# One ring of four PSUM banks, in place of two rings of two, in the attention stage of a hybrid block

## The chip, the cores and the metric
The kernel runs on one core of a Trainium2 chip. The metric is the time of one execution on the device, in microseconds (us). Three runs of the kernel before took 3366.46 us in the median, 3362.8 us at least and 3375.06 us at most.

## The reference
One transformer-like layer over a sequence of 2048 positions of 1024 numbers, all float32. A normalised copy of x is projected to 3096 columns; three groups of mixers (retention, a short gated convolution, native sparse attention) make 1024 columns of them; an output projection and a feed-forward part with a squared relu follow. The part that the change touches is the sparse attention, cut here to what matters:

```python
p_cmp = masked_softmax(einsum(q, k_cmp), cmp_mask)        # compressed branch, 127 windows
o_cmp = p_cmp @ v_cmp
imp   = einsum(p_cmp, overlap)                            # importance of 32 blocks of 64 keys
sel   = top_k(imp + forced, 8)
o_slc = masked_softmax(q @ k[sel], mask) @ v[sel]         # selected branch
o_win = masked_softmax(q @ k[last 256], mask) @ v         # window branch
o     = g0 * o_cmp + g1 * o_slc + g2 * o_win
masked_softmax(s) = exp(s - max(s)) * mask / sum
```

There are 8 query heads in 2 groups of 4 (a group shares keys and values), and heads of 64 numbers.

## The kernel before
The kernel has three stages one after the other, each a block of its own: the projection (`projection_phase`), the mixers (`mixers_phase`), and the output projection with the feed-forward part (`tail_phase`). Only the mixers stage is touched.

The mixers stage takes the sequence in 16 tiles of 128 positions. Attention works on 32 units u: tile i = u // 2 and group g = u % 2. A `Plan` writes one list of steps for the whole stage, and each engine walks the same list from its start to its end and does its own part of each step, in that order. So nothing on an engine overtakes anything ahead of it in the list. Waits between engines are semaphores that count finished steps. The list is made by `merge`, which interleaves two lists in proportion to their lengths; no costs or due times enter it.

The steps that matter here, with TensorE (PE) first:
- `maximum` (u, branch, fill): PE multiplies one head's queries by up to 512 keys into one PSUM bank, positions on the partitions (L1380 and L1386 for the window, L1393 and L1397 for the selected branch); VectorE (DVE) reduces the bank to a row maximum (L1196). After a branch's last fill DVE makes `neg_max` (L1062). Window: 4 fills in a unit; selected: 4 heads x (i // 4 + 1) parts. 448 in all.
- `row` (u, branch): PE turns `neg_max` into a row of a PSUM bank (L1411), and ScalarE (ACT) copies it into the queries' array (L1028). 64 in all.
- `scores` (u, branch, j): PE multiplies the keys of tile j by the four heads' queries, keys on the partitions, into a bank (L1434, L1436, L1439 for a mask; L1423 for the compressed branch), and ACT takes the exponential, or a copy for the compressed branch, into `probs`, a ring of 6 (L1039, L1037). 394 in all.
- `values` (u, branch, j): PE multiplies the probabilities by the values (L1464; L1460 compressed). It waits for ACT's read of the same `scores` step.
- `post` (u, CMP): eleven small DVE instructions from the compressed branch's result to the selected blocks (L1224 to L1247). `lift` and `turn`: ACT copies an accumulated result out (L1021), and PE turns it (L1472). `prep` pieces: work for the tile two ahead, spread over the list: on DVE among others `gates` (L1124 to L1127), `normalise k` and `normalise q` (L1138 to L1147), on PE the fills L1333 to L1351, on ACT squares and copies; `gates` comes in the units with even number.

PSUM has 8 banks. Before: two for `row` and `scores` together (`score_ps`), two for `maximum` (`maxima_ps`), two for the selected branch's accumulation, one (`front_ps`) and one (`prep_ps`) for the rest. The n-th user of `score_ps` waits until ACT has read the user n - 2 (`score_read`), and the n-th maximum until DVE has read the maximum n - 2 (`maxima_read`). The waits stand ahead of PE's first matmul of the step, so everything behind it on PE waits too.

A typical part of the list, behind the window's row of unit 16: scores (14, selected, 5), maximum (15, selected, (1, 1)), values (16, compressed), values (14, selected, 4), post (16, compressed), maximum (15, selected, (2, 0)), fill kz, scores (14, selected, 6), scores (16, window, 6), normalise k, maximum (15, selected, (2, 1)), values (14, selected, 5), scores (16, window, 7), values (16, window, 6), scores (16, window, 8), scores (14, selected, 7), maximum (15, selected, (3, 0)). The DVE part of `gates` stands between maximum (1, 1) and `post`.

Of the kernel before, what the change touches and what calls it, by code (L numbers as in the profile page):

```python
# [25 lines left out]
ACT = mybir.ActivationFunctionType  # L26
# [5 lines left out]
P = 128  # L32
BANK = 512
# [348 lines left out]
HPG = 4  # L382
# [14 lines left out]
PR = 6  # L397
# [26 lines left out]


CMP, SLC, WIN = 0, 1, 2
NBLKS = 32
VCOLS = {CMP: HEAD + NBLKS, WIN: VROWS, SLC: VROWS}

# [24 lines left out]
class Plan:  # L454
# [14 lines left out]
    def __init__(self, tiles):  # L469
        units = tiles * GROUPS  # L470
        first = self.front(0) + self.select(0) + self.front(1) + self.selected_maxima(0)
        self.steps = self.opening() + merge(first, self.prep(1))
        for u in range(units):
            i, g = divmod(u, GROUPS)
            own = [("scores", u, SLC, 0)]
            for j in range(1, i + 1):
                own += [("scores", u, SLC, j), ("values", u, SLC, j - 1)]
            ahead = []
            if u + 2 < units:
                pieces = self.prep(i + 2) if i + 2 < tiles else []  # L480
                half = len(pieces) // GROUPS
                ahead = merge(self.front(u + 2), pieces[g * half:(g + 1) * half])

            self.steps += own[:1]
            if u >= 1:
                self.steps.append(("turn", u - 1, SLC))
            if u + 1 < units:
                self.steps += self.select(u + 1)
                ahead = merge(self.selected_maxima(u + 1), ahead)
            if u >= 1:  # L490
                self.steps.append(("post", u - 1, SLC))
            self.steps += own[1:5] + merge(own[5:] + [("values", u, SLC, i), ("lift", u, SLC)], ahead)
        self.steps += [("turn", units - 1, SLC), ("post", units - 1, SLC)]

        self.scores_n = {}
        self.maxima_n = {}
        self.probs_n = {}
        self.values_n = {}
        for s in self.steps:
            if s[0] == "row":  # L500
                self.scores_n[s[1], s[2], "row"] = len(self.scores_n)
            elif s[0] == "scores":
                self.scores_n[s[1:]] = len(self.scores_n)
                self.probs_n[s[1:]] = len(self.probs_n)
            elif s[0] == "maximum":
                self.maxima_n[s[1:]] = len(self.maxima_n)
            elif s[0] == "values":
                self.values_n[s[1:]] = len(self.values_n)
        self.probs_by = list(self.probs_n)

    @staticmethod
    def opening():
# [45 lines left out]
def mixers_phase(nc, z, early, conv_w, q_gain, k_gain, tables, consts, probs, cmp_k, cmp_v, mixed_out):  # L558
# [22 lines left out]
    plan = Plan(NT)  # L581
# [6 lines left out]
    with ExitStack() as stack:  # L588
        m = Space(nc, stack, "mix")
# [76 lines left out]
        chosen = m.sb("chosen", [P, NBLK])  # L666
        selection = m.sb("selection", [P, P])

        score_ps = [m.ps(f"score{b}", [P, BANK]) for b in range(2)]
        maxima_ps = [m.ps(f"maxima{b}", [P, BANK]) for b in range(2)]  # L670
        selected_ps = [m.ps(f"selected{b}", [P, BANK]) for b in range(2)]
        front_ps = m.ps("front", [P, BANK])
        prep_ps = m.ps("prep", [P, BANK])

        turn_banks = score_ps + maxima_ps + selected_ps
        kc = weighted[:, 0:2, :]
        cmp_sq = weighted[:, 2:4, :]

# [53 lines left out]
        score_read = m.sem("score_read")  # L732
        maxima_sum = m.sem("maxima_sum")
        maxima_read = m.sem("maxima_read")
# [184 lines left out]
        def _(act):  # L919
# [4 lines left out]
            for step in plan.steps:  # L924
                kind, u = step[0], step[1]
                if kind == "cmp":
                    piece = step[2]
                    if piece.startswith("turn"):
                        q = int(piece[5:])
                        j, t0 = divmod(4 * q, NT)  # L930
                        bank = turn_banks[q % len(turn_banks)]
# [5 lines left out]
                    elif piece.startswith("first"):  # L937
                        j = int(piece[6:])
# [11 lines left out]
                elif kind == "prep":  # L950
                    i, piece = step[1:]
                    b, qr = i % 2, i % QR
# [31 lines left out]
                    elif piece == "read k":  # L984
# [3 lines left out]
                        bank = prep_ps[:, :].rearrange("p (k g c) -> p k g c", k=2, g=GROUPS)  # L988
                        s, w = slice(i * P, (i + 1) * P), slice(i % WR * P, (i % WR + 1) * P)
# [4 lines left out]
                    elif piece in ("read q0", "read q1"):  # L994
# [4 lines left out]
                        bank = prep_ps[:, :].rearrange("p (h c) -> p h c", h=HPG)  # L999
                        g = FILLS.index(name) - FILLS.index("q0")  # L1000
                        h = slice(g * HPG, (g + 1) * HPG)
# [3 lines left out]
                elif kind == "weights":  # L1005

                    act.wait_ge(cmp_max_ready, u + 1)
                    if u >= 1:
                        act.wait_ge(score_sum, plan.scores_n[u - 1, CMP, 0] + 1)
                        act.wait_ge(front_read, 2 * u - 1)  # L1010
                    for h in range(HPG):
                        exp = nc.scalar.activation(cmp_weights[:, h, :], front_ps[:, h * P:(h + 1) * P], ACT.Exp,
                                                   bias=neg_max[:, CMP, h:h + 1], accum_out=cmp_sum[:, h:h + 1])
                    exp.then_inc(cmp_weighted, 1)
                elif kind == "lift":
                    branch = step[2]
                    last_use(act, u, branch)
                    if u >= 1:
                        act.wait_ge(turn_sum[branch], u)
                    bank = selected_ps[u % 2] if branch == SLC else front_ps  # L1020
                    nc.scalar.copy(lifted[branch][0:VROWS, :], bank[0:VROWS, :]).then_inc(lift_done[branch], 1)  # L1021
                elif kind == "row":
                    branch = step[2]
                    n = plan.scores_n[u, branch, "row"]
                    qr, g = u // GROUPS % QR, u % GROUPS
                    q = qa_s if branch == SLC else qa_w
                    act.wait_ge(score_sum, n + 1)
                    nc.scalar.copy(q[MAX_ROW:MAX_ROW + 1, qr, g * HPG:(g + 1) * HPG, :],  # L1028
                                   score_ps[n % 2][0:1, :].rearrange("p (h c) -> p h c", h=HPG))\
                        .then_inc(score_read, 1)  # L1030
                elif kind == "scores":
                    n, p = plan.scores_n[step[1:]], plan.probs_n[step[1:]]
                    act.wait_ge(score_sum, n + 1)
                    if p >= PR:
                        act.wait_ge(probs_used, plan.values_n[plan.probs_by[p - PR]] + 1)
                    if step[2] == CMP:
                        ins = nc.scalar.copy(probs[:, p % PR, :], score_ps[n % 2][:, :])  # L1037
                    else:
                        ins = nc.scalar.activation(probs[:, p % PR, :], score_ps[n % 2][:, :], ACT.Exp)  # L1039
                    ins.then_inc(score_read, 1)  # L1040

        @block.vector
        def _(dve):
# [21 lines left out]
            for step in plan.steps:  # L1065
                kind, u = step[0], step[1]
                if kind == "cmp":
# [4 lines left out]
                    elif piece.startswith("turn"):  # L1072
                        q = int(piece[5:])
                        j, t0 = divmod(4 * q, NT)
                        bank = turn_banks[q % len(turn_banks)]
# [37 lines left out]
                elif kind == "prep":  # L1113
                    i, piece = step[1:]
                    b, qr = i % 2, i % QR
# [48 lines left out]
                    elif piece == "read output":  # L1164
                        dve.wait_ge(prep_sum, fill_n(i, "output") + 1)
                        bank = prep_ps[:, :].rearrange("p (two h d) -> p two h d", two=2, h=RET_HEADS)
# [21 lines left out]
                elif kind == "maximum":  # L1188
                    branch, (h, c) = step[2:]
                    i = u // GROUPS  # L1190
                    n = plan.maxima_n[u, branch, (h, c)]
                    bank = maxima_ps[n % 2]
                    dve.wait_ge(maxima_sum, n + 1)
                    keys = (len(plan.key_tiles(u, branch)) if branch == WIN else min(4, i + 1 - 4 * c)) * P
                    dst = top[:, WIN, h:h + 1] if branch == WIN else part_max[:, h, c:c + 1]
# [13 lines left out]
                elif kind == "post":  # L1209
                    branch = step[2]  # L1210
# [53 lines left out]

        @block.tensor
        def _(pe):
            pe.wait_ge(cleared, 1)
            pe.wait_ge(ident_in, 16)

            for step in plan.steps:  # L1270
                kind, u = step[0], step[1]
                i, g = divmod(u, GROUPS)
                qr = i % QR
                if kind == "cmp":
                    piece = step[2]
                    if piece == "bias":
                        for j in range(KINDS):
                            at = BANK - KINDS + j
                            for h in range(GROUPS):
                                for l in range(PAIRS):  # L1280
                                    mm = nc.tensor.matmul(prep_ps[h * HEAD:(h + 1) * HEAD, at:at + 1], w1[:, j, l, :],
                                                          cmp_pe[:, j, l:l + 1], start=l == 0, stop=l == PAIRS - 1)
                        mm.then_inc(bias_sum, 1)
                    elif piece.startswith("turn"):
                        q = int(piece[5:])
                        j, t0 = divmod(4 * q, NT)
# [82 lines left out]
                elif kind == "maximum":  # L1369
                    branch, (h, c) = step[2:]  # L1370
                    n = plan.maxima_n[u, branch, (h, c)]
                    bank = maxima_ps[n % 2]
                    if n >= 2:
                        pe.wait_ge(maxima_read, n - 1)
                    if branch == WIN:

                        slots = sorted(j % WR for j in plan.key_tiles(u, WIN))
# [25 lines left out]
                    nc.tensor.transpose(front_ps[:, BANK - P:], selection[:, :], ident[:, :]).then_inc(select_sum, 1)  # L1403
                elif kind == "row":
                    branch = step[2]
                    n = plan.scores_n[u, branch, "row"]
                    if n >= 2:
                        pe.wait_ge(score_read, n - 1)
                    pe.wait_ge(max_ready[branch], u + 1)
                    for h in range(HPG):  # L1410
                        mm = nc.tensor.transpose(score_ps[n % 2][0:1, h * P:(h + 1) * P],  # L1411
                                                 neg_max[:, branch, h:h + 1], ident[:, :])
                    mm.then_inc(score_sum, 1)
                elif kind == "scores":
                    branch, j = step[2:]
                    n = plan.scores_n[u, branch, j]
                    bank = score_ps[n % 2]
                    if n >= 2:
                        pe.wait_ge(score_read, n - 1)
                    if branch == CMP:  # L1420
                        pe.wait_ge(cmp_weighted, u + 1)
                        for h in range(HPG):
# [595 lines left out]
```

## Time and profile before

| | |
|---|---|
| median of three runs | 3366.46 us |
| profiled execution | 3370.5 us |
| its span, first to last instruction | 3368.7 us |
| mean granted TensorE clock | 0.967 |
| mixers stage, about | 600 to 1713 us of the span |
| PE busy over the span | 94% |

The profile is of one execution. A matmul's shown duration holds its way through the array, and two of them overlap, so a PE that is busy is not a PE at its peak: what a stage loses is read from idle time and from the distance of starts. PEld is the load of the stationary operand, which runs beside the matmul ahead of it.

### The profile page before, as it was taken

The numbers are of one execution on the slowest core, as the hardware profiler recorded it, in microseconds if no ns is written. First come the engines' busy times: TensorE is split into PE (matmuls) and PEld (weight loads), VectorE is DVE, ScalarE is ACT, GpSimd is POOL, SyncE is SP. The second block draws the span as 40 slices with busy tenths as digits, with TensorE's granted clock in tenths as the row PEclk, the third lists the DMA queues.
The fourth block names the chain that finished last, engine by engine and source line by source line (L and its number), as shares of the span: only waits on it lengthen the run. The fifth ranks groups of instructions, "written<-read, shape, count | busy, mean of one in ns | idle before, by whom it ended". The sixth has DMA issues, their size and how long they took to land. (4 is left out here: it accounts for less than half of the span.)

```text
span 3368.7 us, 42734 instructions
## 1 busy us (share of the span) xinstructions
PE 3177.6 (94%) x15498; PEld 2486.4 (74%) x15498; DVE 1475.2 (44%) x2725; ACT 1028.5 (31%) x1668; POOL 1124.9 (33%) x619
## 2 busy tenths in 40 slices
PE   7999999678889999999968999999999999999999
PEld 7999999554555555555547888888887888878887
DVE  3113111456566666666524333453335433354333
ACT  3012000234444444444323222232223322332221
POOL 3212210334242332231024444344443544444442
PEclk9999999678899999999988999999999999999999
DMA  5233221301010100010032333233332333223331
GB/s 177 97 112 99 99 96 48 110 28 65 33 65 33 65 33 33 33 39 7 7 126 89 108 115 112 75 121 122 125 106 75 125 125 125 87 94 119 100 100 62
DMA packets 159646, 285.71 MB, mean 85 GB/s; under 512 B 15007, under 2 KB 122271, under 8 KB 157468
## 3 DMA queue, kind: packets, MB, share of 16 engines
q1 hardware_dynamic: 151324, 271.51, 23.7%
q10 hardware_dynamic: 8192, 12.48, 1.2%
q8 instruction: 81, 1.33, 0.2%
q14 instruction: 49, 0.40, 0.0%
HBM read 241.81 MB, written 42.14 MB: 84 GB/s over the span
## 5 line engine op out<-in xcount | busy, mean ns | idle before, releaser
L1643 POOL TENSOR_TENSOR tail_down_lo<-tail_down_raw,tail_down_hi 128x2048 fp32r<-128x2048 f32 x80 | 368.9, 4611 | 875.3 <-ACT tail_down_hi L1690 875.3
L1790 DVE TENSOR_TENSOR tail_y<-tail_acc,tail_y 128x512 f32<-128x512 f32 x640 | 433.4, 689 | 275.7 <-PE tail_acc L1891 268.9
L1865 PE MATMUL tail_up<-tail_hT_hi,tail_up_hi 128*128 128x512 f32 x1024 | 399.9, 391 | 2.5 <-DVE tail_hT_lo L1814 2.5
L1891 PE MATMUL tail_acc<-tail_down_hi,tail_f_hi 128*128 128x512 f32 x1024 | 400.8, 391 | 0.1
L1865 PE MATMUL tail_up<-tail_hT_lo,tail_up_hi 128*128 128x512 f32 x1024 | 399.4, 390 | 0.0
L1865 PE MATMUL tail_up<-tail_hT_hi,tail_up_lo 128*128 128x512 f32 x1024 | 399.4, 390 | 0.0
L1891 PE MATMUL tail_acc<-tail_down_lo,tail_f_hi 128*128 128x512 f32 x1024 | 398.6, 389 | 0.0
L1891 PE MATMUL tail_acc<-tail_down_hi,tail_f_lo 128*128 128x512 f32 x1024 | 398.5, 389 | 0.0
L1777 DVE TENSOR_TENSOR tail_f<-tail_relu 128x512 f32<-128x512 f32 x128 | 123.9, 969 | 622.1 <-ACT tail_relu L1698 622.1
L328 PE MATMUL proj_acc<-proj_w_hi,proj_hT_hi 128*128 128x344 f32 x1152 | 370.4, 322 | 10.1 <-issue 9.5
L328 PE MATMUL proj_acc<-proj_w_hi,proj_hT_lo 128*128 128x344 f32 x1152 | 368.3, 320 | 0.0
L328 PE MATMUL proj_acc<-proj_w_lo,proj_hT_hi 128*128 128x344 f32 x1152 | 368.1, 320 | 0.0
L1690 ACT CAST tail_down_hi<-tail_down_raw 128x2048 fp32r<-128x2048 f32 x80 | 153.2, 1915 | 596.3 <-PE tail_acc L1891 488.6
L1039 ACT ACTIVATE keys_probs<-mix_score 128x512 f32<-128x512 f32 x362 | 214.9, 598 | 385.0 <-PE mix_score L1436 281.6
L1638 POOL TENSOR_TENSOR tail_up_lo<-tail_up_raw,tail_up_hi 128x2048 fp32r<-128x2048 f32 x64 | 319.4, 4990 | 29.9 <-ACT tail_up_hi L1685 29.9
L1464 PE MATMUL mix_selected<-keys_probs,keys_v_s 128*66 128x512 f32 x544 | 287.2, 610 | 0.0
L268 DVE COPY proj_z_out<-proj_acc 128x344 f32<-128x344 f32 x144 | 74.3, 516 | 423.5 <-PE proj_acc L328 423.5
L1196 DVE TENSOR_REDUCE mix_part_max<-mix_maxima 128x1 f32<-128x512 f32 (+3 forms) x320 | 192.4, 608 | 150.0 <-PE mix_maxima L1393 75.5
L328 PEld LDWEIGHTS proj_acc<-proj_w_hi,proj_hT_hi 128*128 128x128 f32 x1152 | 217.4, 189 | 11.0 <-issue 9.9
L1865 PEld LDWEIGHTS tail_up<-tail_hT_hi,tail_up_hi 128*128 128x128 f32 x1024 | 192.9, 188 | 43.2 <-DVE tail_hT_lo L1814 3.4
L1865 PEld LDWEIGHTS tail_up<-tail_hT_lo,tail_up_hi 128*128 128x128 f32 x1024 | 192.8, 188 | 40.2
L1865 PEld LDWEIGHTS tail_up<-tail_hT_hi,tail_up_lo 128*128 128x128 f32 x1024 | 193.0, 188 | 40.0
(251 smaller groups left out, 5307.5 us busy)
## 6 DMA issues: line engine op xcount, KB each, us to landing
tail_up_raw<-in_w_up SPq DMA_DIRECT2D x64, 1024.0 KB, 5.3
tail_down_raw<-in_w_down SPq DMA_DIRECT2D x64, 1024.0 KB, 4.9
proj_w_raw<-in_w_in SPq DMA_DIRECT2D x18, 1376.0 KB, 6.3
z_scratch<-proj_z_out SPq DMA_DIRECT2D x144, 172.0 KB, 1.8
mix_z<-z_scratch SPq DMA_DIRECT2D x16, 1548.0 KB, 6.8
tail_down_raw<-in_w_out SPq DMA_DIRECT2D x16, 1024.0 KB, 4.9
proj_x_tile<-in_x ACTq DMA_DIRECT2D x16, 512.0 KB, 4.1
mixed_scratch<-mix_mixed SPq DMA_DIRECT2D x16, 512.0 KB, 3.0
```

Source lines behind the costliest of these rows:

```text
L268: nc.vector.tensor_copy(z_out[:, s, :], acc[s][:, 0:BW]).then_inc(copied, 1)
L328: mm = nc.tensor.matmul(acc[s][:, 0:BW], a[:, k, rows], w[:, u, k, :], start=k == 0 and a is h_hi and w is w_hi, stop=k == KT - 1 and w is ...
L1039: ins = nc.scalar.activation(probs[:, p % PR, :], score_ps[n % 2][:, :], ACT.Exp)
L1196: nc.vector.tensor_reduce(dst, bank[:, 0:keys], AX_X, ALU.max).then_inc(maxima_read, 1)
L1464: mm = nc.tensor.matmul(bank[0:VROWS, :], v, probs[:, p % PR, :], start=j == tiles[0], stop=j == tiles[-1])
L1638: nc.gpsimd.tensor_tensor(up_lo[:, b, :, :], up_raw[:, :, :], up_hi[:, b, :, :].bitcast(F32), ALU.subtract).then_inc(up_lo_done, 1)
L1643: nc.gpsimd.tensor_tensor(dn_lo[:, b, :, :], dn_raw[:, :, :], dn_hi[:, b, :, :].bitcast(F32), ALU.subtract).then_inc(dn_lo_done, 1)
L1690: nc.scalar.copy(dn_hi[:, b, :, :], dn_raw[:, :, :]).then_inc(dn_hi_done, 1)
L1777: nc.vector.tensor_tensor(f[:, t % 2, :], relu[:, t % 2, :], relu[:, t % 2, :], ALU.mult).then_inc(f_done, 1)
L1790: nc.vector.tensor_tensor(y[:, yb, tt, cols], acc[i % AR][:, :], y[:, yb, tt, cols], ALU.add).then_inc(added, 1)
L1865: mm = nc.tensor.matmul(up_ps[t % 2][:, :], w[:, b, k, cols], h[:, k, :], start=k == 0 and w is up_hi and h is h_hi, stop=k == KT - 1 and ...
L1891: mm = nc.tensor.matmul(acc[i % AR][:, :], a[:, first + k, tt * P:(tt + 1) * P], w[:, b, k, c * BANK:(c + 1) * BANK], start=k == 0 and a i ...
```

## The change
The two rings become one of `SCORE_BANKS` = 4 banks. The plan walks its steps once and gives a bank to each `row`, `scores` and `maximum` step in turn, and notes which step used this bank before, the fourth user back, of whichever kind. PE waits for the read of that one. Readers and writers take the bank from the plan. The number and order of steps, of matmuls and of reads stay the same, and so does the number of banks.

```diff
+        self.bank = {}
+        self.bank_before = {}
+        users = []
+        for s in self.steps:
+            if s[0] in ("row", "scores", "maximum"):
+                self.bank[s] = len(users) % SCORE_BANKS
+                self.bank_before[s] = users[-SCORE_BANKS] if len(users) >= SCORE_BANKS else None
+                n = (self.scores_n[s[1], s[2], "row"] if s[0] == "row" else
+                     self.scores_n[s[1:]] if s[0] == "scores" else self.maxima_n[s[1:]])
+                users.append(("maxima" if s[0] == "maximum" else "scores", n))
...
-        score_ps = [m.ps(f"score{b}", [P, BANK]) for b in range(2)]
-        maxima_ps = [m.ps(f"maxima{b}", [P, BANK]) for b in range(2)]
+        score_ps = [m.ps(f"score{b}", [P, BANK]) for b in range(SCORE_BANKS)]
...
+            def bank_read(step):
+
+                if plan.bank_before[step] is not None:
+                    kind, n = plan.bank_before[step]
+                    pe.wait_ge(maxima_read if kind == "maxima" else score_read, n + 1)
...
-                    bank = maxima_ps[n % 2]
-                    if n >= 2:
-                        pe.wait_ge(maxima_read, n - 1)
+                    bank = score_ps[plan.bank[step]]
+                    bank_read(step)
...
-                    n = plan.scores_n[u, branch, j]
-                    bank = score_ps[n % 2]
-                    if n >= 2:
-                        pe.wait_ge(score_read, n - 1)
+                    bank = score_ps[plan.bank[step]]
+                    bank_read(step)
```

## Rows read from the trace of the kernel before
**Rows 1.** The page: PE's busy tenths and granted clock in 40 slices
```profile
PE   7999999678889999999968999999999999999999
...
PEclk9999999678899999999988999999999999999999
```
**Rows 2.** Windows: length, busy us of PE, PEld, DVE, ACT, POOL; clock
```profile
660.00:1048.00 388.00, 320.67 (x1534) 199.72 (x1532) 230.06 (x589) 158.00 (x388) 134.40 (x173) 0.84 0.13 47
1048.00:1713.00 665.00, 631.47 (x2871) 353.12 (x2870) 399.06 (x917) 301.14 (x663) 143.34 (x182) 1.00 0.09 32
```
**Rows 3.** Waits of PE's weight loads, then of PE: us in total, times, longest
```profile
PEld mix_score L1434 <- ACT mix_qa_s L1028: 31.5, 32, 2.1
...
PEld mix_maxima L1380 <- DVE mix_top L1196: 22.9, 42, 1.1
...
PEld mix_maxima L1393 <- DVE mix_part_max L1196: 13.1, 28, 1.9
...
PEld mix_maxima L1380 <- DVE mix_part_max L1196: 12.3, 18, 0.8
...
PEld mix_score L1434 <- ACT keys_probs L1039: 8.7, 25, 0.6
...
PE mix_maxima L1380 <- DVE mix_top L1196: 5.1, 12, 0.7
```
**Rows 4.** Timeline of PEld: first and last stop of a maximum
```profile
707.52 0.19 PEld L1393 LDWEIGHTS mix_maxima<-keys_ka_s,mix_qa_s 96*128 96x128 f32 x1 [0.33 <-DVE mix_part_max L1196]
...
1630.00 0.18 PEld L1380 LDWEIGHTS mix_maxima<-keys_ka_w,mix_qb 64*128 64x128 f32 x1 [0.38 <-DVE mix_top L1196]
```
**Rows 5.** Timeline of DVE and PE, window maxima of unit 16
```profile
1110.81 0.54 DVE L1196 TENSOR_REDUCE mix_top<-mix_maxima 128x1 f32<-128x384 f32 x1
1111.69 0.56 DVE L1196 TENSOR_REDUCE mix_top<-mix_maxima 128x1 f32<-128x384 f32 x1 [0.34 <-PE mix_maxima L1386]
...
1110.94 0.49 PE L1380 MATMUL mix_maxima<-keys_ka_w,mix_qb 64*128 64x128 f32 x2 [0.57 <-DVE mix_part_max L1196]
```
**Rows 6.** Timeline of DVE and PE, selected maxima beside unit 16's window
```profile
1118.83 0.69 DVE L1196 TENSOR_REDUCE mix_part_max<-mix_maxima 128x1 f32<-128x512 f32 x1 [1.55 <-PE mix_maxima L1397]
...
1120.36 1.75 DVE L1126 RECIPROCAL mix_swish<-mix_swish 128x256 f32<-128x256 f32 x1
...
1126.21 0.69 DVE L1196 TENSOR_REDUCE mix_part_max<-mix_maxima 128x1 f32<-128x512 f32 x1
...
1123.02 0.80 PE L1434 MATMUL mix_score<-mix_qa_w,keys_ka_w 97*128 97x512 f32 x1
...
1124.91 1.04 PE L1464 MATMUL mix_front<-keys_probs,keys_v_w 128*66 128x512 f32 x2 [0.85 <-ACT keys_probs L1039]
...
1127.02 0.59 PE L1393 MATMUL mix_maxima<-keys_ka_s,mix_qa_s 96*128 96x512 f32 x1
```
**Rows 7.** Timeline of DVE and PE, the same place for unit 19
```profile
1221.15 1.29 DVE L1196 TENSOR_REDUCE mix_part_max<-mix_maxima 128x1 f32<-128x512 f32 x2
...
1221.77 0.39 PE L1434 MATMUL mix_score<-mix_qa_w,keys_ka_w 97*128 97x512 f32 x1
```
**Rows 8.** Timeline: first and last step whose new wait would stop PE
```profile
782.95 0.42 DVE L1196 TENSOR_REDUCE mix_part_max<-mix_maxima 128x1 f32<-128x256 f32 x1
783.33 0.78 PE L1434 MATMUL mix_score<-mix_qa_w,keys_ka_w 97*128 97x512 f32 x1
...
1564.28 1.28 DVE L1196 TENSOR_REDUCE mix_part_max<-mix_maxima 128x1 f32<-128x512 f32 x2
1564.62 0.60 PE L1411 MATMUL mix_score<-keys_ident,mix_neg_max 128*1 128x128 f32 x4
```
**Rows 9.** Windows of 3 to 4 us around stops
```profile
1041.00:1045.00 4.00, 2.57 (x15) 1.20 (x13) 2.30 (x8) 2.30 (x5) 1.30 (x3) 0.98 0.00 0
1045.00:1048.00 3.00, 3.00 (x12) 1.85 (x10) 1.49 (x5) 1.29 (x3) 2.92 (x5) 0.50 0.01 3
```

More of the change, by code:

```diff
@@ L426 @@
 CMP, SLC, WIN = 0, 1, 2
+SCORE_BANKS = 4
 NBLKS = 32
@@ L673, in mixers_phase @@
         prep_ps = m.ps("prep", [P, BANK])
-        turn_banks = score_ps + maxima_ps + selected_ps
+        turn_banks = score_ps + selected_ps
         kc = weighted[:, 0:2, :]
@@ L1028, in _ @@
                     nc.scalar.copy(q[MAX_ROW:MAX_ROW + 1, qr, g * HPG:(g + 1) * HPG, :],
-                                   score_ps[n % 2][0:1, :].rearrange("p (h c) -> p h c", h=HPG))\
+                                   score_ps[plan.bank[step]][0:1, :].rearrange("p (h c) -> p h c", h=HPG))\
                         .then_inc(score_read, 1)
@@ L1036, in _ @@
                     if step[2] == CMP:
-                        ins = nc.scalar.copy(probs[:, p % PR, :], score_ps[n % 2][:, :])
+                        ins = nc.scalar.copy(probs[:, p % PR, :], score_ps[plan.bank[step]][:, :])
                     else:
-                        ins = nc.scalar.activation(probs[:, p % PR, :], score_ps[n % 2][:, :], ACT.Exp)
+                        ins = nc.scalar.activation(probs[:, p % PR, :], score_ps[plan.bank[step]][:, :], ACT.Exp)
                     ins.then_inc(score_read, 1)
@@ L1371, in _ @@
                     n = plan.maxima_n[u, branch, (h, c)]
-                    bank = maxima_ps[n % 2]
-                    if n >= 2:
-                        pe.wait_ge(maxima_read, n - 1)
+                    bank = score_ps[plan.bank[step]]
+                    bank_read(step)
                     if branch == WIN:
@@ L1405, in _ @@
                     branch = step[2]
-                    n = plan.scores_n[u, branch, "row"]
-                    if n >= 2:
-                        pe.wait_ge(score_read, n - 1)
+                    bank_read(step)
                     pe.wait_ge(max_ready[branch], u + 1)
                     for h in range(HPG):
-                        mm = nc.tensor.transpose(score_ps[n % 2][0:1, h * P:(h + 1) * P],
+                        mm = nc.tensor.transpose(score_ps[plan.bank[step]][0:1, h * P:(h + 1) * P],
                                                  neg_max[:, branch, h:h + 1], ident[:, :])
@@ L1415, in _ @@
                     branch, j = step[2:]
-                    n = plan.scores_n[u, branch, j]
-                    bank = score_ps[n % 2]
-                    if n >= 2:
-                        pe.wait_ge(score_read, n - 1)
+                    bank = score_ps[plan.bank[step]]
+                    bank_read(step)
                     if branch == CMP:
```

## The prediction
> **What bounds the kernel now.** I read the page first: PE is busy in nine tenths or more of nearly every slice of the projection and of the tail, and its clock is full there. The lower digits of both stand in the mixers stage, slices 8 to 21, above all in its first half and at its end [rows 1]. The change touches that stage alone. The windows split it in two: from 660 to 1048 us PE is busy 83% at a clock of 0.84, from 1048 to 1713 us 95% at 1.00 [rows 2]. DVE is busy 59 to 60%, ACT 41 to 45%, so no other engine fills the stage. PE is the one whose time counts, since it walks its steps in order, but its busy share flatters it, because durations of pipelined matmuls overlap; what it loses has to be read from waits.
>
> The waits name the reasons [rows 3]. The largest named one, for the copied row of maxima at a unit's start (31.5 us, 32 times), is a chain of latencies that no bank shortens. The next class is the one that the change addresses: PE's weight loads for a maximum wait for DVE's read of the maximum two back, 22.9 + 13.1 + 12.3 = 48.3 us in 88 waits. The first is at 707.5 us, the last at 1630.0 us [rows 4], so they cover the whole stage. The ring of two for scores binds less: 8.7 us for ACT's reads [rows 3].
>
> **Part one: the stops that go.** A maximum now needs the fourth user back, of either kind. In unit 16 the window's second maximum starts at 1110.94 us, after 0.57 us of idle PE, just when DVE is done with the maximum two back; the same bank under the new ring was free 3.2 us earlier. DVE itself then idles 0.34 us before the read at 1111.69, because PE came late [rows 5]. I walked all 906 users of the two rings in this way. What a stop costs is its distance from the step before, less the usual distance for that kind of step. All stops at the end of an old read make 42.9 us by this, and 38.5 us of it, in 83 stops, go, since the fourth user back had been read by then. That lies between a lower and an upper end: PE's own idle time before these matmuls, of which the largest part is 5.1 us [rows 3] and which is some 11 us in all, understates (a matmul's modelled end covers idle array time); the weight loads' 48.3 + 8.7 = 57 us overstates, as they idle beside a running matmul.
>
> Not all of the 38.5 us comes back. Where the window's row stands right behind the last of its four maxima, PE arrives earlier and then waits for DVE's four reductions of 0.56 us and `neg_max`; only DVE's idle gaps, such as the 0.34 us, are won there in place of about 0.7 us. That concerns about a dozen units and takes away some 5 us, and I take 3 us more for small ones elsewhere: 30 us realised.
>
> **Part two: the stops that come.** Counted along the list, the new predecessor is farther back than the old one for 434 users, the same distance for 198, and nearer for 268. The nearer ones matter where DVE is late. Each unit has such a place. Beside unit 16 DVE starts the selected maximum (1, 1) at 1118.83, then does `gates` with its reciprocal of 1.75 us, then the eleven instructions of `post`, and only at 1126.21 the read of maximum (2, 0), which ends at 1126.90 [rows 6]. Before, PE passes by: its next maximum that needs that bank is (3, 0), at 1127.02, and it does four steps of scores and values in between. Under the new order scores (16, window, 7), which ran at 1123.02, is the fourth user behind maximum (2, 0). So a ScalarE-read score now waits for a VectorE-read maximum: 3.9 us of stopped PE, and behind it stand two more window tiles, their values, and the maximum (3, 0) that DVE needs for its row. DVE is not held up at that moment, but it runs dry later, since (3, 0) comes about 3 us later, and with it the row that opens the next unit. The wait of 0.85 us at 1124.91 for ACT's exponential vanishes inside the stop, so the net is 3.1 us.
>
> Over the whole list 27 users would be stopped if every time stayed as it is, the first at 783.33 us (its read ends at 783.37), the last at 1564.62 (read ends about 1564.96) [rows 8]. Twelve are over 1 us, in units 8 to 28 and nearly all in those with `gates`: 1.1, 1.6, 3.7, 1.3, 3.5, 4.0, 2.7, 2.1, 1.6, 2.3, 1.5 and 1.7 us, together 27.1 us. Thirteen scores and rows are small, 3.7 us together: in the other units `post` alone stands there, as at unit 19, where the read of (2, 0), the first of two in 1.29 us, ends at about 1221.84 and scores start at 1221.77 [rows 7]. Two maxima would wait once more for the same late DVE, and that time isn't counted twice. Waits for ACT that fall inside the stops give back about 5 us (some 4 us in units 8, 12, 14 and 16, 1 us in others). Realised: 26 us.
>
> The two do not feed on each other much: in unit 16 DVE idles 1.55 us before 1118.83 until PE's maximum arrives [rows 6], so if PE is earlier, DVE's late chain is earlier by the same. The ends for this part are 15 us, if a second half of each stop is absorbed in waits later in the unit (the row copy, `lift`), and 35 us, if none is and the two maxima count in full.
>
> **Part three: clock.** After 4 us in which PE was busy 2.57 us, the clock was 0.50 over the next 3 us [rows 9]. That is the lower level, 1.2 GHz. A stop of 3 to 4 us leaves PE as empty as that. Units 12, 14 and 16 have such stops, 18, 20 and 24 perhaps; 3 us at half clock, as from 1045 to 1048, lose up to 1.5 us. On the other side some 20 of the stops that go lie before 1048 us, where the clock is at 0.84 and each saving can bring some of it back. I take 3 us lost, between 6 won and 12 lost. The Trainium skill (TensorE: Matmul & The Clock Gate, "A second HAM failure mode: psum-queue depth-cycling") says that short idles from cycling through PSUM banks let the clock swing; by it alone the removal of 83 small stops would bring clock back rather than lose it, while the trace's own point is that long stops cost it.
>
> All else costs nothing: each step has one bank wait before and after (on a count long passed, where the old one was free), the matmuls, reads and DMAs are the same, the semaphores too, and the opening's use of banks 0 and 1 is over before the first unit. SP's and POOL's queues are not moved past anything. No DMA bounds the stage.
>
> **Sum.** 3370.5 - 30 + 26 + 3 = 3369.5 us on the profiled execution. That one stood 4 us over the median, so the median becomes 3366.5 - 1 = 3365.5 us; I say 3365.
>
> **Rivals.**
> - Faster: the many small stops were the stage's real limit. All 38.5 us come back, the new stops are absorbed to half (15 us), and the clock before 1048 us regains 6 us: 3366.5 - 29.5 = 3337 us. For it speaks that the old stops lie in every unit, against it that DVE's late chain is continuous to the end of the unit. The Trainium skill (Perfetto Trace Analysis, "Optimization Strategy") says that the same gap repeating on the engine that should be saturated can mean too little PSUM for the next tile; a shared ring gives each burst more banks, and this rival is what that would bring.
> - Slower: a mixed ring ties scores to DVE. In the units with `gates` the full 35 us of stops hits, of which 12 us of clock are not yet part, and of the gains only 19 us (half) come back, since PE runs into DVE at each window row: 3366.5 + 35 + 12 - 19 = 3394 us; it decides from the point where the read of maximum (2, 0) ends over 2 us behind PE's arrival at the second window score. For it speak the six units in which that is so already; if PE comes earlier there and DVE does not, they grow.
> - No effect: DVE paces both ends, the saved time is waited out at the rows, and the new stops fill waits that were there: 3366 us.
>
> **How the numbers follow.** A run of this kernel can tell about 0.5%, 17 us, from no change: 3349.6 to 3383.3 us. The forecast (gains and stops about cancel) has 0.54, no effect 0.11, faster 0.20, slower 0.15. Of the faster rival nearly all lies beyond 17 us, of the slower one nearly all; the forecast's own range is 3350 to 3381. So 0.19 faster, 0.65 within, 0.16 slower. The range 3343 to 3386 leaves about one in ten out at each end.
>
> **What would show it.** Right: PE's waits for DVE at L1380 and L1393 (there under new line numbers) fall from 48 us to under 10; new waits appear of the scores' first matmul on DVE's maxima reads, 20 to 30 us in some 12 to 25 places, longest near 4 us, in units with `gates`; the mixers stage keeps its length within 10 us. Wrong: those waits under 10 us (then faster), or more than 40 us, or the clock between 1048 and 1713 us under 0.97 (then slower).

## The result: 22 us slower, and the profile after

The changed kernel took 3392.56 us in the median of six runs (3386.76 to 3396.48), beside 3370.65 us for the kernel before in its six runs (3362.8 to 3375.95). The ratio is 1.0066, 95% interval 1.0053 to 1.0080. The forecast was 3365 us in a range of 3343 to 3386, with 0.65 on no measurable change; the slower rival had 0.15 and 3394 us. So the range missed, and the side with it.

The profiled execution is the slowest of the six (3396.48 us, with a span of 3394.7 us); the one of the kernel before, 3370.5 us, lay at the median. So the two traces stand 26 us apart and the medians 22. The first view is the windows at the limits of rows 2 (columns as there); the matmuls are the same, only their times move.

```profile
660.00:1048.00 388.00, 321.90 (x1513) 198.15 (x1512) 220.64 (x576) 153.09 (x380) 128.26 (x162) 0.83 0.13 47
1048.00:1713.00 665.00, 622.24 (x2813) 349.17 (x2812) 398.96 (x921) 292.21 (x648) 147.32 (x188) 0.98 0.09 32
```

In the window up to 1048 us the shares look alike, though 7 us of the loss have come by then (unit 12 begins 5.3 us later, the first unit 1.4 us earlier). From 1048 to 1713 us PE did 2813 matmuls where it did 2871 [rows 2], at a clock of 0.98 in place of 1.00. The last matmul of the stage ended at 1710.0 us before and at 1737.0 us after: 27.0 us, one more than the whole span grew (26.0 us). The tail gained or lost nothing that matters.

The waits of PE's weight loads, as in rows 3. The tile of a maximum is now called `mix_score` too, so the lines tell the steps apart: L1396 and L1409 are window and selected maxima, L1446 is scores, L1425 the row.

```profile
PEld mix_score L1446 <- DVE mix_part_max L1207: 37.1, 23, 4.3
...
PEld mix_score L1446 <- ACT mix_qa_s L1039: 23.4, 24, 2.1
...
PEld mix_score L1396 <- DVE mix_top L1207: 11.4, 22, 0.8
...
PEld mix_score L1425 <- DVE mix_part_max L1207: 9.4, 11, 2.2
...
PEld mix_score L1396 <- DVE mix_part_max L1207: 5.2, 7, 0.8
...
PEld mix_score L1409 <- DVE mix_part_max L1207: 2.9, 10, 0.3
```

The first line is new: scores wait for VectorE's maxima, 37.1 us in 23 waits, the longest 4.3 us. The maxima's own waits for VectorE fell from 48.3 us [rows 3] to 11.4 + 5.2 + 2.9 = 19.5 us.

The place of rows 6, for unit 16, in the timeline of VectorE and then of TensorE after the change:

```profile
1129.38 0.69 DVE L1207 TENSOR_REDUCE mix_part_max<-mix_score 128x1 f32<-128x512 f32 x1 [1.55 <-PE mix_score L1413]
...
1130.90 1.75 DVE L1137 RECIPROCAL mix_swish<-mix_swish 128x256 f32<-128x256 f32 x1
...
1136.74 0.69 DVE L1207 TENSOR_REDUCE mix_part_max<-mix_score 128x1 f32<-128x512 f32 x1
...
1142.38 0.69 DVE L1207 TENSOR_REDUCE mix_part_max<-mix_score 128x1 f32<-128x512 f32 x1 [3.25 <-PE mix_score L1409]
```

```profile
1133.11 1.02 PE L1476 MATMUL mix_selected<-keys_probs,keys_v_s 128*66 128x512 f32 x2
1137.48 0.79 PE L1446 MATMUL mix_score<-mix_qa_w,keys_ka_w 97*128 97x512 f32 x1 [3.35 <-DVE mix_part_max L1207]
...
1138.49 1.91 PE L1476 MATMUL mix_front<-keys_probs,keys_v_w 128*66 128x512 f32 x2
1139.41 1.41 PE L1446 MATMUL mix_score<-mix_qa_w,keys_ka_w 97*128 97x512 f32 x1
```

The read of maximum (2, 0) starts at 1136.74 and ends at 1137.43, and PE's second window score starts at 1137.48. Between this score and the values before it lay 0.46 us in rows 6's execution; now 4.4 us. Behind the stop matmuls last longer (1.41 us at 1139.41, for 0.80 us of the same step before), and the granted clock is lower there, as the window below shows. And VectorE, which was busy through in this place before, now idles 3.25 us at 1142.38 until PE delivers maximum (3, 0). The unit lasts 33.2 us in place of 29.6.

The granted clock over the 3.6 us behind this stop, in a window of after:

```profile
1137.40:1141.00 3.60, 3.52 (x6) 1.62 (x6) 1.63 (x5) 1.07 (x2) 0.00 (x0) 0.53 0.00 0
```

Unit by unit (from one unit's first selected score to the next one's), the loss sits where the forecast had put it: in the intervals with even number from 8 to 26 it is 3.5, 4.4, 5.5, 3.6, 1.4, 1.8, 2.4, 3.4, 4.5 and 0.8 us, 31.3 us together; the odd ones from 9 on lose 0.5 us more in all, and intervals 0 to 7 bring 3.5 us. That is 28.4 us from the first unit to the last, and the first began 1.4 us earlier.

A sum over all steps, each step's distance to the one before compared between the two traces, gives: the removed stops -19.9 us, the new stops +32.9 us, other steps that only one of the traces ran at the lower clock +14.7 us (25.1 after, less 10.4 before), all else about +0.5 us. Together 28.2 us, over the stage from 705 us on. The time at the lower clock (1.2 GHz; the trace knows only this and the full 2.4 GHz) between the first and the last unit rose from 95.6 to 128.4 us in these two executions.

### The profile page after: what moved, and what is told of

It is laid out like the page before. It is cut to its first block and busy times, and to the rows that moved or that the text cites. A ratio compares the mean times of both kernels' runs of the same rounds, so it can differ in the third digit from the quotient of the medians.

```text
span 3394.7 us, 42736 instructions
## 1 busy us (share of the span) xinstructions
PE 3190.6 (94%) x15498; PEld 2489.9 (73%) x15498; DVE 1467.9 (43%) x2725; ACT 1028.2 (30%) x1668; POOL 1125.0 (33%) x619
## 5 line engine op out<-in xcount | busy, mean ns | idle before, releaser
L1476 PE MATMUL mix_selected<-keys_probs,keys_v_s 128*66 128x512 f32 x544 | 295.1, 625 | 0.0
L1207 DVE TENSOR_REDUCE mix_part_max<-mix_score 128x1 f32<-128x512 f32 (+3 forms) x320 | 192.4, 608 | 183.5 <-PE mix_score L1409 94.6
```

The costliest lines, as they stand in the source:

```text
L1207: nc.vector.tensor_reduce(dst, bank[:, 0:keys], AX_X, ALU.max).then_inc(maxima_read, 1)
L1476: mm = nc.tensor.matmul(bank[0:VROWS, :], v, probs[:, p % PR, :], start=j == tiles[0], stop=j == tiles[-1])
```

## The experiments

Every experiment was timed in five rounds beside the kernel before on the same chip; a ratio is to those runs. Every execution also has its mean granted clock on record; the table behind x10 gives what follows from it. Medians of the kernel before were 3372.61 us (x1 to x4), 3372.28 us (x5 to x7), 3372.62 us (x8, x9) and 3373.64 us (x10).

**x1: the new waits alone.** In the kernel before, with its two rings of two, `row` and `scores` also wait for the read of the fourth user back where it is a maximum:

```diff
+                if s[0] != "maximum" and len(users) >= 4 and users[-4] is not None:
+                    self.fourth[s] = users[-4]
...
+                    if step in plan.fourth:
+                        pe.wait_ge(maxima_read, plan.fourth[step] + 1)
```

> The kernel before with its two rings of two as they are, and one thing added: each row and scores step also waits for the read of the fourth user back where that is a maximum (no bank needs it). So it has the stops that the change brings and none of what it takes away. Theory (the change loses by scores that wait for maxima which VectorE reads late, plus the clock that these stops cost): +31 us of stops and 10 to 16 us of clock, so 3410 to 3420 us beside a before of 3370; the cold time between the first and the last unit rises from 96 us to about 125 us. Rival A (the stops are absorbed, the loss has another cause, such as the placement of the banks): 3370 to 3380 us. Rival B (stops cost their own length and the clock falls by chance): about 3400 us, cold time as before.

Measured: 3393.89 us (3387.69 to 3407.24), ratio 1.0070 (1.0053 to 1.0087). The waits that no bank needs cost 21 us, as much as the whole change. Rival A falls: no new placement of banks is in this kernel. The size was below the theory's 40 to 50 us and nearest to its rival B (about 3400 us, and no more time at the lower clock). In its profiled execution the new stops sum to 31.7 us by the step distances, but the time at the lower clock was 86.3 us, not more than before, and its six executions agree with that in the mean (table below): here long stops did not cost clock over the stage, though the 3.7 us behind the one at unit 16 had a clock of 0.54 in this trace too. About 11 us were returned by other waits behind the stops: the old stop of maximum (2, 2), the wait for ScalarE's exponential and the one for `lift`.

**x2: the changed kernel again**, as the base for the others on that chip.

> The changed kernel as it is, on the same chip as the others, as their base: 3385 to 3400 us, ratio 1.005 to 1.009 to the kernel before.

Measured: 3394.69 us (3385.64 to 3399.39), ratio 1.0055 (1.0042 to 1.0068). Its profile has 124.2 us at the lower clock, so the rise over 95.6 us appears in both profiled executions of the changed kernel. Each of the two was the slowest of its set, though, and the rise is smaller in the mean of all (table below).

**x3: the stops filled with work that nobody needs.** Ahead of the twelve long stops PE makes 4 to 15 matmuls into the idle accumulation bank:

```diff
+                    if step[1:] in FILLERS:
+                        pe.wait_ge(selected_read, current)
+                        for _ in range(FILLERS[step[1:]]):
+                            nc.tensor.matmul(selected_ps[(current + 1) % 2][:, :], ident_bf[:, :],
+                                             causal[:, :].unsqueeze(1).to_broadcast([P, HPG, P]),
+                                             start=True, stop=True)
                     bank_read(step)
```

> The changed kernel, and ahead of the twelve scores and rows that are stopped for over 1 us PE makes 4 to 15 matmuls of 512 bf16 columns (106 in all) into the accumulation bank that is idle then; nothing reads them. At full clock one takes 0.21 us, so they fit into the stops. If the clock is what the stops cost beyond their length (theory), the clock stays at its upper level there: 8 to 16 us faster than the changed kernel, 3376 to 3384 us. If the stops' length is all (rival B), no change within 4 us, 3390 us. If the fillers lengthen the way (they run past the stop's end), up to 10 us slower than the changed kernel.

Measured: 3380.57 us (3372.11 to 3385.08), ratio 1.0022 (1.0013 to 1.0031): 14 us faster than x2, by 106 more matmuls. The timeline of PE at unit 16 shows the fillers in the stop and the score right behind them, as a distance of 3.5 us, which the new wait would have taken anyway:

```profile
1117.25 3.40 PE L1437 MATMUL mix_selected<-keys_causal,keys_ident_bf 128*128 128x512 bf16 x15
1120.77 0.50 PE L1455 MATMUL mix_score<-mix_qa_w,keys_ka_w 97*128 97x512 f32 x1
```

The window behind it has the full clock, where the changed kernel had 0.53:

```profile
1120.70:1124.30 3.60, 3.53 (x13) 1.86 (x14) 1.87 (x6) 2.16 (x4) 0.00 (x0) 1.00 0.00 0
```

The time at the lower clock fell to 81.9 us from 124.2, between x3's fastest execution and x2's slowest; in the means of all executions it fell by 21 us. The stops kept their length (32.7 us by the step distances, of which the fillers now take most), so rival B falls: 14 us of the changed kernel's time hang on what PE does in its stops. They are not all part of the change's loss, since the filled kernel spends less time at the lower clock than the kernel before does (81.9 against 95.6 us in the traces, 219 against 227 us in the means). The Trainium skill (TensorE: Matmul & The Clock Gate, "HAM oscillation — how this bites in real kernels") describes waits that throttle the array so that the next work starts cold; the two windows agree.

**x4: the same four banks, given by the estimated read.** Each step takes the bank whose last user is read first by a plain count of steps:

```diff
+                b = due.index(min(due))
+                self.bank[s], self.bank_before[s] = b, users[b]
...
+                if s[0] == "maximum":
+                    due[b] = maximum = max(maximum + 1, at + 3, post + 8)
+                else:
+                    due[b] = at + 1
```

(`at` is the step's place in the list, `post` that of the last compressed `post`, plus 3 where `gates` stands up to 12 steps ahead of it.)

> The changed kernel with another choice of the bank: still four banks for all three kinds of steps, but each step takes the bank whose last user is read first by a plain estimate (a scores step one step later, a maximum three steps later, and not before eight steps, eleven with gates, behind the compressed branch's post). By a walk over the trace of before, 1.2 us of new stops are left of 34. Theory: the gain alone is left, 18 to 22 us of old stops and no extra cold time: 3345 to 3358 us beside a before of 3370. Rival A (one ring of four costs by itself, whatever the order): 3385 us or more. Rival C (gains are waited out elsewhere): 3366 to 3372 us.

Measured: 3362.83 us (3359.60 to 3365.74), ratio 0.9969 (0.9958 to 0.9981): 10 us faster than the kernel before and 32 us faster than x2, from nothing but another assignment of banks. Rival A falls for good. The gain is smaller than the theory had (3345 to 3358 us): the removed stops are 19.1 us by the step distances, but the other steps that ran at full clock in both traces grew by 6.5 us. The second window score of unit 16 stands right behind the values again, and the wait for the exponential is back:

```profile
1122.33 1.02 PE L1486 MATMUL mix_selected<-keys_probs,keys_v_s 128*66 128x512 f32 x2
1122.79 0.80 PE L1456 MATMUL mix_score<-mix_qa_w,keys_ka_w 97*128 97x512 f32 x1
...
1124.66 1.04 PE L1486 MATMUL mix_front<-keys_probs,keys_v_w 128*66 128x512 f32 x2 [0.83 <-ACT keys_probs L1060]
```

**x5, x6, x7: VectorE's late chain made shorter**, in the kernel before, in the changed one and in x4. The reciprocal and the product of `gates` are left out, so the retention's output is not gated:

```diff
-                        link(nc.vector.tensor_scalar(swish[:, qr, :], swish[:, qr, :], 1.0, None, ALU.add))
-                        link(nc.vector.reciprocal(swish[:, qr, :], swish[:, qr, :]))
-                        nc.vector.tensor_tensor(swish[:, qr, :], swish[:, qr, :], zt[:, b, RG:RG + RW],
-                                                ALU.mult).then_inc(gates_ready, 1)
+                        nc.vector.tensor_scalar(swish[:, qr, :], swish[:, qr, :], 1.0, None,
+                                                ALU.add).then_inc(gates_ready, 1)
```

> The kernel before with most of the gates piece left out on VectorE: the reciprocal (1.75 us) and the product of the swish gate are not computed (so the retention's output is not gated as it should be), one addition stays, some 2.5 to 3 us less of VectorE in each of 16 units. It is the base for the next run. Theory: the old rings' stops behind the late maximum (2, 0) shrink too, so 3358 to 3368 us.

> The changed kernel with the same part of gates left out. Theory (the loss comes from maxima that VectorE reads late, and gates plus post make it late): the stops over 1 us go, 5 to 8 us of stops are left (from 33), and the cold time falls to the one of the kernel before; against the base x5 it is between 6 us faster and 3 us slower, in place of 22 us slower. Rival A (the ring costs by itself): 20 us slower than x5, as with full gates. Rival D (post alone makes VectorE late enough): 10 to 15 us slower than x5.

> The ring of four with banks given by the estimated read, and the same part of gates left out. Theory: no late maximum was in its way before, so it stands to the base x5 as it did to the kernel before with full gates: 6 to 12 us faster than x5, and 0 to 8 us faster than x6. Rival C (what it gained came from the late maxima in the old rings): equal to x5 within 3 us.

Measured: x5 3369.00 us, ratio 0.9994 (0.9985 to 1.0003); x6 3362.31 us, 0.9974 (0.9964 to 0.9985); x7 3348.86 us, 0.9930 (0.9914 to 0.9945). In the kernel before, the shorter `gates` changed nothing measurable, where 4 to 14 us had been expected. With full `gates` the change costs 22 us, with short ones it brings 7: the same edit with 3 us less of VectorE in 16 units. Rival D is out as well (it wanted 10 to 15 us slower). The waits of scores in the changed kernel with short gates:

```profile
PEld mix_score L1444 <- DVE mix_part_max L1205: 23.1, 23, 2.6
```

They went from 37.1 to 23.1 us, not to the 5 to 8 us expected: `post` alone still makes VectorE late by up to 2.6 us. At the twelve steps that x3 fills, the distances to the step before exceed those of the kernel before by 27.7 us in the changed kernel and by 13.6 us here. The turn is clock as well: 76.6 us at the lower level against 107.2 in x5's trace, and 216 against 239 us in the means of twelve executions each. At 0.3 to 0.5 us for each (below) these 22 us are worth 7 to 11 us, all of what x6 gains on x5. The base x5 itself stood higher than the kernel before (239 against 221 us), and why is not shown. x7 is 20 us faster than its base, twice what x4 was, and outside the expectation; 25 us less at the lower level in the means (213 against 239) are worth 8 to 13 us of it.

**x8, x9, x10: `gates` moved in the list**, out of the row with `post`, with nothing left out:

```diff
-PIECES = ("squares", "fill qq", "sums", "read qq", "gates", "fill kz", "normalise k", "read kz",
-          "normalise q", "high", "low", "fill scores", "read scores", "fill output", "read output", "fill k", "read k",
+PIECES = ("squares", "fill qq", "sums", "read qq", "fill kz", "normalise k", "read kz",
+          "normalise q", "high", "low", "fill scores", "read scores", "gates", "fill output", "read output", "fill k", "read k",
```

> The ring of four with banks by the estimated read (x4), all of the computation, and the gates piece moved in the list: from the first half of a tile's pieces, where it stands ahead of post, to the second half, behind the read of the retention scores, where VectorE has idle time and post is some ten steps away. Theory (the late VectorE chain is gates and post in a row): 3 to 12 us faster than x4, 3351 to 3360 us. Rival (the move only shifts the lateness to the other units): 3362 to 3370 us.

> The kernel before with its two rings of two and the same move of gates, as the base for x8. Theory: without the ring the late chain stops PE little, so within 5 us of the kernel before, 3365 to 3375 us, and x8 is 10 to 16 us faster than this. Rival (the move alone brings the gain): equal to x8 within 4 us.

> The changed kernel (banks in the order of steps) with the same move of gates as x8 and x9. Its base is x9 (two rings of two, gates moved, 3342.5 us), the other end is x8 (3320.6 us). Theory (the ring in the order of steps loses only where a late maximum stands four users ahead of scores, and gates ahead of post is what makes it late): the long stops are gone, 5 to 10 us of short ones behind post stay; 10 to 18 us faster than x9, 3325 to 3333 us, so the same change that cost 22 us is then a gain. Rival (the order of steps is bad by itself, and only banks by the estimated read gain): 3340 us or more.

Measured: x9 (two rings) 3342.50 us, ratio 0.9916 (0.9903 to 0.9928); x10 (the ring of the change) 3336.29 us, 0.9891 (0.9875 to 0.9907); x8 (banks by the estimated read) 3320.61 us, 0.9848 (0.9835 to 0.9861). The move by itself brings 30 us, which neither side of x9's expectation had, nor had x8's. On top of it the change gains 6 us, less than the 10 to 18 expected but on the other side of zero from its 22 us loss, and the ring by the estimated read gains 22. x8 beats both kernels, by 52 and about 72 us.

The windows from the first unit to the last, of x9 and of x8, after that of the kernel before:

```profile
710.10:1686.70 976.60, 898.33 (x4178) 519.39 (x4179) 601.43 (x1427) 431.09 (x988) 255.66 (x325) 0.95 0.11 38
```

```profile
710.80:1658.30 947.50, 877.66 (x4178) 509.73 (x4179) 593.70 (x1427) 431.11 (x988) 254.25 (x324) 0.97 0.11 39
```

```profile
708.90:1636.10 927.20, 868.00 (x4178) 505.32 (x4178) 592.11 (x1427) 430.08 (x988) 254.03 (x324) 0.98 0.11 40
```

The same 4178 matmuls take 29 us less in x9 and 49 us less in x8: PE is busy for 20.7 and 30.3 us less, and idle for 8.5 and 19.1 us less. The clock explains part: 59.2 and 45.7 us at the lower level, against 95.6, of which at most half is lost time, so up to 18 and 25 us. It was not the waits for maxima that fell in x9 (the three classes of rows 3 sum to 52.6 us there, for 48.3), but those for the copied row (31.5 to 24.1 us) and for `lift` (21.6 to 14.5 us). Why the move shortens these was not tested.

In x10's profile most of the waits of scores for maxima are still there:

```profile
PEld mix_score L1446 <- DVE mix_part_max L1207: 30.4, 24, 3.3
```

The distances at the twelve steps exceed those of the kernel before by 19.2 us, so the short stops behind `post` had been taken too lightly there too, and the 6 us are no proof that the ring's stops had gone.

**The clock of all executions.** The mean granted clock of each execution gives its time at the lower level: twice what is missing from 1, times the span. Against the three traces of the kernel before, the changed one and x1 this is right within 5 us. Means over the whole execution, with their standard errors:

| kernel | executions | at the lower level, us |
|---|---|---|
| before (x1 to x4) | 18 | 227 ± 2 |
| the change, first timing | 6 | 239 ± 5 |
| x2, the change again | 5 | 240 ± 7 |
| x1, new waits alone | 6 | 230 ± 8 |
| x3, filled stops | 11 | 219 ± 3 |
| x4, banks by the estimated read | 6 | 224 ± 4 |
| before (x5 to x7) | 23 | 221 ± 2 |
| x5, x6, x7, short `gates` | 12, 12, 6 | 239 ± 2, 216 ± 3, 213 ± 5 |
| before (x8, x9) | 11 | 222 ± 3 |
| x9, x8, moved `gates` | 6, 5 | 193 ± 3, 166 ± 2 |
| before (x10) | 9 | 226 ± 3 |
| x10, moved `gates` | 5 | 173 ± 3 |

Within one kernel the executions with more time at the lower level are the longer ones: over these 141, each against its own kernel's mean, 1 us more at the lower level goes with 0.3 us more of time; at half speed it can't cost more than 0.5. By these two bounds (an estimate) the change's 12 us more at the lower level are 4 to 6 us of its loss, and x3's 21 us less are 6 to 10 us of its 14. The rest of the 14 lies within the errors of these means. Beside the clock the change then costs 13 to 18 us with full `gates`, 0 to 5 with short ones, and between -2 and 4 with moved ones (x10 has 19 us less at the lower level than x9, 6 to 10 us of time): the ring in the order of steps shows no clear gain of its own in any of the three. The banks by the estimated read gain 7 to 14 us beside the clock in all three (x4, x7, x8).

## Why the prediction was wrong, step by step

- **What bounds the stage: right.** The span's change is the mixers stage's, and PE's waits carry it.
- **The stops that come: right in mechanism, place and size.** The walk gave 30.8 us for scores and rows; the trace shows 32.9 us by the same measure, one by one: 3.9 us at unit 16 (forecast 3.9), 3.6 at 12 (3.7), 2.7 at 20 (2.1), 2.2 at 18 (2.7); the twelve long ones together 27.7 us (27.1). x1 shows that these waits alone can make a loss of this size (21 us). What the forecast took off for waits that fall inside the stops, 5 us, was about 11 in x1.
- **The stops that go: this step failed; the term was mis-sized.** "38.5 us of it, in 83 stops, go" measured 19.9. The usual distance for a kind of step was taken without regard to the step behind it. Window maxima start later behind the selected branch's `values` than selected maxima do (0.95 us behind the start of the values, against 0.46), whether the bank is free or not. Where such a start happened to fall on the end of a read, the plain distance was booked as a stop. The window's fourth maximum of unit 16 is one: 11.64 us behind its unit's start before, 11.63 after, 0.95 us behind the values in both. After the change its bank had been read at 1124.81 us, and its weight load still did not start until 1126.32, while the load of the values in front of it had run ahead of its matmul (the bracket names the last read that was over, not the one it needed):

```profile
1125.14 0.37 PEld L1476 LDWEIGHTS mix_selected<-keys_probs,keys_v_s 128*66 128x66 f32 x2
1126.32 0.29 PEld L1396 LDWEIGHTS mix_score<-keys_ka_w,mix_qb 64*128 64x128 f32 x2 [0.81 <-DVE mix_top L1207]
```

  Bounds from two rows (11 to 57 us) did hold 19.9, and the middle was not the answer.
- **"30 us realised": failed for a second reason.** What PE gained at one stop it partly waited out at the next thing. In unit 16 the second window maximum comes 0.63 us sooner, measured from the unit's start (1110.94 less 1104.13 before [rows 5], 1120.86 less 1114.69 after); then the fill of `qq`, which before started without idle, waits for GpSimd's rotation, and starts 8.47 us behind the unit's start, for 8.48 before:

```profile
1120.86 0.50 PE L1396 MATMUL mix_score<-keys_ka_w,mix_qb 64*128 64x128 f32 x2
...
1123.16 0.63 PE L1350 MATMUL mix_prep<-keys_ident,mix_qq 128*128 128x128 f32 x4 [0.72 <-POOL keys_zk L892]
```

  The forecast named `row` as the place where gains are lost and put 3 us on all others. x4, the ring without its new stops, puts the realised gain at 10 us, for the 30 forecast.
- **Clock: right in sign, and low.** The part named what rows 9 show, and then bounded it by six stops: 3 us. The sum over the steps of the two profiled executions has 14.7 us, but in the mean of the eleven executions the 12 us more at the lower level are worth 4 to 6 us. x3's 14 us are what filling the stops brings, not what the change cost.
- **The signs.** The maxima's waits fell to 19.5 us and not under 10; the new waits of scores came in 23 places but with 37.1 us, above the 20 to 30; the stage grew by 27 us and not by up to 10. None of the three signs of "wrong" (waits under 10 us, over 40 us, a clock under 0.97) appeared, so they were set too wide to catch this result.
- **The rivals.** The slower one had the right time (3394 against 3392.6) by the wrong sum: 35 + 12 - 19, where the trace has 32.9 less 19.9, 13 us of stops less gains, and 14.7 of clock, and the medians less of clock. That its time fits is luck: the stops hit less hard than it said, and the gains were near its half. Its chance of 0.15 was too low, since both mis-sized terms lay on its side. No effect is excluded by the interval, and the faster rival by all.

What stays open: x1's loss (21 us) and x4's gain (10 us) do not add up to the change's loss of 22; 11 us are left. x1's executions have 230 us at the lower level in the mean, the changed kernel's 239, which is worth 3 to 5 us of them; why the same long stops cost less clock in x1 is not shown, nor where the other 6 to 8 us are. x1's executions also spread the most (3387.69 to 3407.24 us).

## What to carry to other kernels

A shared ring in the order of steps makes a fast reader's users wait for a slow reader's. Give out a bank by when its last user will be read, and ask of each consumer where in its own queue it runs late: here the change's sign turned when 3 us of VectorE work in front of `post` went, though the clock's part is as large as the small gain that came, and moving this work was worth more than any ring. To price a wait that goes, compare with the same pair of steps, not with the same step, and then look for the next producer that is only just in time. Before one trace's time at the lower clock is taken for the kernel's, compare the granted clocks of all its executions: here the profiled ones showed a rise of 29 to 33 us, and the means over all executions one of 12.

## What the runs showed of the hardware

- 106 matmuls that nobody needs made the kernel 14 us faster (x3 against x2): a stop of 4 us was followed by 3.6 us at a granted clock of 0.53, the same stop filled by 15 matmuls in 3.40 us by 1.00.
- A 512-column bf16 matmul in such a row of fillers took about 0.21 us from start to start (15 in 3.40 us, the last one's own 0.38 us included).
- Executions of one and the same kernel differ by nearly 50 us at the lower clock (x1: a mean granted clock of 0.962 to 0.969), and each such us goes with about 0.3 us of time (141 executions, each against its own kernel's mean).
- A weight load of 64 rows by 128 columns for a window maximum started 0.81 us after the load before it had ended, with its own matmul, although its bank was free (after, 1126.32 us); the load of the values ahead of it ran 0.23 us before its matmul (1125.14 and 1125.37 us).
